# Hybrid decoder layer: order of the next group's blocks, the scan outputs and the turning of the normalised outputs on TensorE

### Which function is being tuned?

```python
proj = h @ w_in[i]
pool_in, z, xbc, dt_raw, g_pool, g_ssm = jnp.split(proj, SPLITS, axis=-1)
...
xbc = jax.nn.silu(causal_depthwise_conv(xbc, conv_w, conv_b))
...
y = ssd_scan(xs, dt, a, bm, cm)
y = y + d_skip.astype(jnp.float32)[:, None] * xs.astype(jnp.float32)
y = y.reshape(b, l, SSM_INNER) * jax.nn.silu(z.astype(jnp.float32))
yg = y.reshape(b, l, SSM_GROUPS, SSM_NORM_GROUP)
yg = yg * lax.rsqrt(jnp.mean(yg * yg, axis=-1, keepdims=True) + RMS_EPS)
y = (yg.reshape(b, l, SSM_INNER) * norm_w.astype(jnp.float32)).astype(z.dtype)
return y @ out_w
```

### Which lines change?

In the chunks of two tiles, the next group's blocks 0 and 1 are multiplied inside the scan of this group: block 0 before the outputs of step 2, block 1 before those of step 3. In all chunks, TensorE turns a group's normalised outputs behind the next group's block 2, where it did behind block 1, and ScalarE takes them up after the first block of x and its convolution weights, where it did before them.

```diff
+            def ahead(c, j):
+
+                return 2 if j and CHUNK[c] == NT else 0
+
+            def block_ahead(c, j, n):
+
+                if n >= ahead(c, j):
+                    return
+                channels(c, bank(c, j * MA, n), block_in(c, j * (8 // RING), n), xT).then_inc(block_done, 1)
+
             def front_a1(c, j, blocks):
...
                 for n in blocks:
                     until(o((0, 2, 4, 6, 9, 13, 16)[n]))
+                    if n < ahead(c, j):
+                        continue
                     w = block_in(c, j * (8 // RING), n)
...
                 for s in range(2 * nt):
                     if s < 2 * nt - 1:
                         scan_scores(c, j, s + 1)
+                    if j + 1 < AJ and s >= 2:
+                        block_ahead(c, j + 1, s - 2)
                     until(o((22, 25, 28, 30)[s]))
...
                 for j in range(AJ):
-                    front_a1(c, j, range(2))
+                    front_a1(c, j, range(3 if j else 2))
                     if j:
                         front_a3(c, j - 1)
...
                     else:
-                        front_a1(c, j, range(2, 7))
+                        front_a1(c, j, range(3 if j else 2, 7))
...
                 act.activation(gps[:, :, 0:tc], src, ACT.Sigmoid).then_inc(main_free, 1)
-                if j:
-                    until(o(5))
-                    turned_y(c, j - 1)
...
                 conv_weights(c, j, 0)
+                if j:
+                    turned_y(c, j - 1)
                 until(o(9))
                 raw_conv(c, j, 1)
```

### Where does the old version spend its time?

How to read it: one execution, slowest core, us unless ns; L and a number is a source line. 1 busy time by engine, 2 the same in 40 slices (tenths; PEclk the granted TensorE clock), 3 DMA queues, 4 the chain that set the end, 5 groups by cost and what they waited for, 6 DMA issues and landing times.

```text
span 3814.8 us, 46161 instructions
## 1 busy us (share of the span) xinstructions
PE 2980.0 (78%) x16052; PEld 2113.1 (55%) x16052; DVE 2682.6 (70%) x5763; ACT 1039.2 (27%) x2694; POOL 2063.9 (54%) x1839
## 2 busy tenths in 40 slices
PE   8985988989889979899888879999877874443443
PEld 8874876677777537777675427777764421000000
DVE  3327864988865878677576877677776875677666
ACT  5511542244322114443312114344312110001000
POOL 0004543556554566666566677577656677445553
PEclk9996998999999979899999869999988866555555
DMA  6567998999888989999899999999999999999997
GB/s 238 202 251 308 398 403 352 372 371 365 326 335 341 393 335 396 378 354 391 323 411 405 390 351 410 360 393 391 388 389 400 354 364 363 420 421 421 421 421 321
DMA packets 316566, 1394.94 MB, mean 366 GB/s; under 512 B 35376, under 2 KB 40880, under 8 KB 251824
## 3 DMA queue, kind: packets, MB, share of 16 engines
q0 software_dynamic: 262656, 1073.86, 72.1%
q1 hardware_dynamic: 52384, 313.42, 20.9%
q10 hardware_dynamic: 1296, 4.72, 0.3%
HBM read 1387.66 MB, written 4.19 MB: 365 GB/s over the span
## 4 chain that ended last, share of the span: by engine, by line
PE 35%; DMA 17%; POOL 8%; issue 8%; DVE 7%; ACT 2%; another core or an unknown queue 1%; DVEq 1%; ACTq 0%; POOLq 0%
PE main L639 14%; POOL rowbuf L596 6%; PE vbank L727 6%; DMA rowbuf<-ev,idx 5%; DMA rowbuf<-euv,idx 4%; PE main L647 3%; DMA ring<-euv,idx 3%; PE main L853 2%; DVE acc L1672 2%; PE turn L710 2%; PE main L838 2%; DVE rowbuf L1646 2%; DMA merged<-euv,idx 2%; DMA xT<-euv,idx 2%
## 5 line engine op out<-in xcount | busy, mean ns | idle before, releaser
L596 POOL DMA_INDIRECT rowbuf<-eu,idx x714 | 837.6, 1173 | 940.9 <-DVE hdot L1646 368.6
L596 POOL DMA_INDIRECT rowbuf<-ev,idx x713 | 761.6, 1068 | 402.9 <-issue 198.3
L639 PE MATMUL main<-xT,ring 128*128 128x256 f32 (+1 forms) x4480 | 823.4, 344 | 59.5 <-issue 25.5
L1646 DVE CUSTOM_DVE_ANT_0 rowbuf<-rowbuf,hb 128x1024 f32<-128x1024 f32 x620 | 757.3, 1223 | 142.5 <-DMA rowbuf<-eu,idx 60.3
L639 PEld LDWEIGHTS main<-xT,ring 128*128 128x128 f32 x4480 | 731.7, 196 | 157.0 <-issue 84.9
L727 PE MATMUL vbank<-rowbuf,vdiag 64*64 64x512 f32 x3008 | 556.8, 754 | 242.8 <-ACT vdiag L1058 98.6
L1672 DVE SCALAR_TENSOR_TENSOR acc<-rowbuf,hact,acc 128x1024 f32<-128x1024 f32 x421 | 541.9, 1287 | 84.2 <-DMA rowbuf<-ev,idx 63.2
L727 PEld LDWEIGHTS vbank<-rowbuf,vdiag 64*64 64x64 f32 x3008 | 138.8, 158 | 566.6 <-issue 385.4
L1058 ACT ACTIVATE vdiag<-spots,hact 128x64 f32<-128x64 f32 x536 | 167.8, 342 | 615.0 <-DVE hact L1655 299.0
L838 PE MATMUL main<-late,ring 128*128 128x256 f32 (+1 forms) x1280 | 233.9, 345 | 34.8 <-issue 26.6
L1646 DVE CUSTOM_DVE_ANT_0 rowbuf<-rowbuf,hbank 128x1024 f32<-128x1024 f32 x178 | 215.3, 1215 | 63.1 <-issue 31.2
(11 more groups left out here) (250 smaller groups left out, 3938.9 us busy)
## 6 DMA issues: line engine op xcount, KB each, us to landing
ring<-wblocks SPq DMA_DIRECT2D x280, 1024.0 KB
rowbuf<-eu,idx POOLq DMA_INDIRECT x714
rowbuf<-ev,idx POOLq DMA_INDIRECT x713
pw<-poolw SPq DMA_DIRECT2D x20, 256.0 KB
h_out<-acc ACTq DMA_DIRECT2D x8, 512.0 KB
xT<-xt SPq DMA_DIRECT2D x3, 1024.0 KB
zy<-x SPq DMA_DIRECT2D x3, 1024.0 KB
craw_ln<-ln1g SPq DMA_DIRECT2D x5, 512.0 KB
```

The costliest lines, as they stand in the source:

```text
L596: pool.indirect_dma_start(rows[r], None, (eu, ev)[table], bass.IndirectOffsetOnAxis(ap=idx[c % 2][:, u, k:k + 1], axis=0)).then_inc(row_re ...
L639: last = pe.matmul(dst_[:, ct * tc:(ct + 1) * tc], w[:, k, ct * P:(ct + 1) * P], src[:, k, 0:tc], start=(k == 0), stop=(k == KD - 1))
L1646: last = dve.tensor_tensor_reduce(r, r, h, 1.0, 0.0, ALU.mult, ALU.add, hdot[:, g % 2, k:k + 1])
```

### How long did it take before?

| | |
|---|---|
| median of 3 runs | 3804.76 us (3798.83 to 3807.04) |
| profiled execution, its own time | 3816.61 us |
| its span in the profile | 3814.8 us |
| TensorE matmul, busy | 2980.0 us (78%) |
| VectorE | 2682.6 us (70%) |
| GpSimd | 2063.9 us (54%) |
| ScalarE | 1039.2 us (27%) |
| DMA | 1394.94 MB, mean 366 GB/s |

### What happened to the run time?

Run time went up by 0.86%.

The changed kernel takes 3849.64 us (median of 17 runs), the kernel before 3814.5 us on the same chips (17 runs; the 3804.76 us above is the median of three of them). The ratio of the times is 1.0086, with a 95% interval of 1.0057 to 1.0116: slower, by about 33 us.

A forecast was written before the change was run, and what follows sets the result against it. TensorE was taken to bound the kernel around the scan outputs. 40 us lost to bank waits against 20 to 25 gained left 15 to 20 us net on TensorE, hence 3819 us, range 3788 to 3846.

The forecast's parts named there:

- That the third block would stand for its bank: Next group's third block, two-tile chunks: TensorE waits for ScalarE to empty the first bank, 4 to 5 us, nine times.
- What the blocks would fill: Idle TensorE time before scan outputs 2 and 3 in the nine groups: about 16 us by number, perhaps 25.
- The net of the two: Bank waits against filled gaps on TensorE: 40 us lost, 20 to 25 gained, net loss 15 to 20 us.
- That filled idle time is gained time: Before scan outputs 2 and 3: the 20 to 25 us of TensorE idle time filled was counted wholly as gain.
- That idle time costs its own length: Before the third block: nine waits of 4 to 5 us were counted as 36 to 45 us lost on TensorE.
- The rival in the prediction: Blocks also cover VectorE's stalls, every long wait goes: 52 us gained against 36 lost, 3789 us; any faster outcome got 0.29.

### Why the prediction had the direction and missed the size

The change made the kernel slower by 0.86% (1.0057 to 1.0116), 33 us; 14 us (0.4%) were forecast. Forecast were 3819 us, in a range of 3788 to 3846, and 3849.64 us was measured. Of the 30.6 us between the two, 9.7 are the kernel before itself, whose median over more runs is 3814.5 and not 3804.76 us; the rest is the size of the effect.

**The main cause.** The loss comes from putting two blocks of 7 us inside the scan instead of one; no part of the turning in it was found. With both blocks inside and the turning put back the kernel took 1.009 of the kernel before, with the turning alone 1.0011 (0.9975 to 1.0048), with one block inside 0.9991, 0.9979 and 0.9976 in three variants, none told apart from 1. The second block has two prices. One is that TensorE has nothing left to do during the normalisation and stands, here for a PSUM bank. It is about half of the loss: three kernels that had both blocks inside but emptied the bank early took 1.0046, 1.0032 and 1.0039, so 1.0086 falls to about 1.004 (the intervals overlap). The other, the 0.4% that stays, is shown by its size only; its cause is open. It goes with VectorE standing for the scan outputs behind the blocks: 80 to 102 us in the five kernels with two blocks inside, 44 to 51 in the three with one, 39 before.

**That the third block would stand for its bank: right.** There are two banks, and the third block needs the one that ScalarE empties only behind the normalisation. Nine waits were forecast and nine came. Their size was put at 3.8 us, then 4 to 5; they took 5.41 to 7.72 us, 55.3 in all against 36 to 45. The 3.8 us was reckoned from where the first block began in the kernel before. There the last outputs and row sums ran at the lower clock behind a gap and took 7.9 us; after the change the gap was filled, they took 4.4 us, and TensorE was ready earlier.

**What the blocks would fill: this term was misread.** 20 to 25 us of idle time before the outputs of steps 2 and 3 were forecast to go. All of it went, 41.9 us. The forecast took an idle time summed over the last two chunks of two tiles for that of all three, halved it to 43 us since the weight queue was in it, and shared it out by number. TensorE's own was 30.2 us in those two chunks and 38.1 us in the first, and the first held 21 of the 42.2 us before the outputs concerned.

**The net of the two was near by luck.** 55.3 us lost and 41.9 gained leave 13.4 us, where 15 to 20 were forecast, since both terms were too small. The kernel lost 33 us, so about 20 lie in what the sum left out.

**That filled idle time is gained time: this step failed.** With the bank wait taken away and the gaps filled, the forecast's own sum gives a kernel some 40 us faster than before; it was 0.3 to 0.5% slower, in three variants. The prediction priced VectorE only as a gain. TensorE stood before the outputs since VectorE had not yet read the outputs before them (in one group, where TensorE stood 5.77 us, VectorE had itself stood 4.70 us, for something that the profile doesn't name); with a block there, VectorE stands for the next ones instead. In the first chunk of two tiles, where VectorE also does the convolutions, it stood 5.87 us for the outputs of one step, and 45 us later TensorE stood 5.68 us for what hangs on that convolution, where it had been 1.17 us. Over the kernel with the bank emptied early, TensorE's waits behind the convolutions rose from 14.2 to 39.9 us, which takes back over half of the 42 gained; with one block and the same early copy they were 12.6 us, but 24.8 us with one block in the later slot, and that kernel lost nothing. That the one wait makes the other is argued from their order and not shown by a run.

**That idle time costs its own length: not borne out, but only in part decided.** A wait for the normalisation, put into the kernel before nine times with nothing else changed, made 44.8 us of idle time and cost 58 us (38 to 78). In the changed kernel the granted clock was 0.50 (1.2 GHz) behind such a wait where it had been 1.00 (2.4 GHz), and the next block took 8.5 to 10.2 us and not 7.07: nine of them 83.2 us against 63.6. But the filled gaps had had nearly the same price: the scan outputs, which came behind them, took 204.6 us after the change and 222.3 before it. TensorE's busy time rose by 15.8 us in all for the same instructions; with the turning put back it rose by 0.6 us and the loss was the same, and with one block inside by 12.9 us and there was no loss. So the clock doesn't account for the 20 us that the sum missed.

**The rival in the prediction** (all long waits go, 3789 us) had its condition met, since all of them went, and still fell: what it left out is the same.

**What stays open.** That VectorE's wait is the cause of the 0.4% is argued from how it goes with the count of blocks. A kernel in which VectorE's scan was spread over more of its row work took away only a third of the wait, gave the gathers another to stand for, and stayed at 1.0039. The rival, that row sums on TensorE stand behind the blocks and hold their buffers, is not borne out: put ahead of the blocks, they freed their buffers earlier than before the change (66 against 76 us of waiting in those stages), and the ratio stayed at 1.0032 (1.0002 to 1.0061). That run leaves it open whether the gathers' longer wait for VectorE's dot products (121 us after 71) took the gain back.

### What carries over to other kernels?

Before moving work forward into a gap, ask what it covered where it stood: here two blocks of 14 us lay over a normalisation for which TensorE otherwise stands 5 to 8 us, and one of them had to stay. Count the buffers too: with two banks, work moved ahead by two takes both, and the next piece waits for whoever empties the first. And look at the other side of a gap in front of a handover between two engines: here a filler of 7 us left VectorE standing up to 7.9 us for its next input. And check over which stretch a view was summed before sharing its total out.

### What did the runs show of the hardware?

An idle stretch of 5.67 us on TensorE took the granted clock from 1.00 to 0.50, and the blocks behind the nine such stretches (5.41 to 7.72 us) ran 1.5 to 3.1 us longer than the 7.07 us at the full clock. Such a fall also stood behind a gap of 5.77 us that the change filled: over the outputs behind it the clock was 0.50 before the change and 1.00 after. The Trainium skill, "TensorE: Matmul & The Clock Gate", section "Why this matters for your kernels", has the direction; the sizes are this kernel's.
